# Expert gate and up products with the weights as the stationary operand

**Trace summary.** One profiled execution on the slowest core, in us unless ns is written; L12 is line 12 of the kernel. 1 busy time (PEld: TensorE's weight loads), 2 busy tenths in 40 slices (PEclk: granted clock), 3 DMA queues, 4 the chain that ended last, 5 costly groups with the idle time before them and its releaser, 6 DMA issues.

```text
span 2783.5 us, 33502 instructions
## 1 busy us (share of the span) xinstructions
PE 2659.3 (96%) x12878; PEld 2232.6 (80%) x12878; DVE 1657.3 (60%) x1999; ACT 1342.9 (48%) x1447; POOL 220.2 (8%) x247
## 2 busy tenths in 40 slices
PE   6999999997998399999999999999999999999997
PEld 4888888887886388888888888888888888888886
DVE  4465465624326576666666666667666666666666
ACT  5233332322343255555555555555555555555555
POOL 2011010101110100000000000000000000000010
PEclk7999999999999599999999999999999999999999
DMA  4000000116532556676676676666667667667666
GB/s 147 16 27 28 23 32 19 35 39 216 177 114 91 212 211 237 229 246 234 237 243 231 234 249 225 234 236 239 238 232 243 234 236 247 228 232 255 220 237 258
DMA packets 64021, 509.58 MB, mean 183 GB/s; under 512 B 7600, under 2 KB 8240, under 8 KB 39376
## 3 DMA queue, kind: packets, MB, share of 16 engines
q1 hardware_dynamic: 46224, 449.41, 44.5%
q0 software_dynamic: 17728, 59.24, 7.1%
HBM read 471.21 MB, written 37.75 MB: 183 GB/s over the span
## 4 chain that ended last, share of the span: by engine, by line
PE 65%; DVE 1%; DMA 0%; POOL 0%; issue 0%; ACT 0%; DVEq 0%; POOLq 0%
PE s_bank L1689 12%; PE s_bank L1688 12%; PE p_bank L1691 12%; PE s_bank L1690 12%; PE p_bank L1692 12%; PE etb L1668 1%; PE etb L1669 1%; DMA xp<-ffn_in,next_token 0%; DVE ew_raw L1523 0%; POOL xs L1341 0%; DVE where L974 0%; DVE table L975 0%; DVE best L973 0%; DVE x_parts L1563 0%; DVE table L1544 0%
## 5 line engine op out<-in xcount | busy, mean ns | idle before, releaser
L1556 DVE TENSOR_TENSOR big_lo<-ew_raw,big_hi 128x4096 fp32r<-128x4096 f32 x192 | 849.5, 4425 | 403.3 <-ACT big_hi L1401 403.2
L1401 ACT CAST big_hi<-ew_raw 128x4096 fp32r<-128x4096 f32 x192 | 698.3, 3637 | 75.7 <-PE p_bank L1692 58.2
L1688 PE MATMUL s_bank<-big_hi,x_parts 128*128 128x512 f32 x1024 | 403.3, 394 | 1.4 <-DVE x_parts L1565 1.4
L1689 PE MATMUL s_bank<-big_hi,x_parts 128*128 128x512 f32 x1024 | 399.4, 390 | 0.0
L1690 PE MATMUL s_bank<-big_lo,x_parts 128*128 128x512 f32 x1024 | 399.1, 390 | 0.0
L1691 PE MATMUL p_bank<-big_hi,x_parts 128*128 128x512 f32 x1024 | 399.1, 390 | 0.0
L1692 PE MATMUL p_bank<-big_lo,x_parts 128*128 128x512 f32 x1024 | 398.8, 389 | 0.0
L61 PE MATMUL bank<-big_hi,w_hi 128*128 128x512 f32 x576 | 235.2, 408 | 2.0 <-PEq L120 1.9
L63 PE MATMUL bank<-big_hi,w_lo 128*128 128x512 f32 x576 | 226.0, 392 | 0.0
L62 PE MATMUL bank<-big_lo,w_hi 128*128 128x512 f32 x576 | 225.4, 391 | 0.0
L1691 PEld LDWEIGHTS p_bank<-big_hi,x_parts 128*128 128x128 f32 x1024 | 192.5, 188 | 40.7
(11 more groups left out here) (255 smaller groups left out, 3733.6 us busy)
## 6 DMA issues: line engine op xcount, KB each, us to landing
ew_raw<-in_expert_weights SPq DMA_DIRECT2D x192, 2048.0 KB, 7.7
w_raw<-in_w_heads SPq DMA_DIRECT2D x48, 256.0 KB, 2.9
tab<-in_tables POOLq DMA_DIRECT2D x20, 512.0 KB, 5.3
x_in<-in_x SPq DMA_DIRECT2D x12, 512.0 KB, 4.6
x_d<-in_x POOLq DMA_DIRECT2D x12, 512.0 KB, 4.8
residual<-x_d POOLq DMA_DIRECT2D x12, 512.0 KB, 2.9
ffn_in<-h_d POOLq DMA_DIRECT2D x12, 512.0 KB, 2.9
ew_raw<-residual SPq DMA_DIRECT2D x12, 512.0 KB, 5.4
```

The costliest lines, as they stand in the source:

```text
L1401: nc.scalar.copy(w_hi[:, c % RING], raw[:, c % RAW]).then_inc(hi_done, 1)
L1556: nc.vector.tensor_tensor(w_lo[:, c % RING], raw[:, c % RAW], w_hi[:, c % RING].bitcast(F32), ALU.subtract).then_inc(lo_done, 1)
L1688: nc.tensor.matmul(s_bank[i][:], operand[:, t, S_HI], hi, start=a, stop=False)
L1689: nc.tensor.matmul(s_bank[i][:], operand[:, t, S_LO], hi, start=False, stop=False)
```

**Old kernel.**

| | before |
|---|---|
| median of 3 runs | 2783.36 us (2783.2 to 2784.57) |
| the profiled execution, its own time | 2785.26 us |
| its span in the profile | 2783.5 us, granted TensorE clock 0.978 |
| busy TensorE matmul / weight load | 2659.3 us (96%) / 2232.6 us (80%) |
| busy VectorE / ScalarE / GpSimd | 1657.3 us (60%) / 1342.9 us (48%) / 220.2 us (8%) |
| in 1900 to 2010 us (expert layer) | TensorE busy 110.0 of 110 us, granted clock 1.00, DMA share 0.68, 238 GB/s |

**Task.**

```python
affinity = jax.nn.softmax((xt @ w_router).astype(jnp.float32), axis=-1)
g, idx = lax.top_k(affinity.T, cap)          # cap = 64 (prompt), 128 (sample)
xe = xt[idx]                                 # d = 1024
he = jax.nn.silu(jnp.einsum("ecd,edf->ecf", xe, w_gate)) * jnp.einsum("ecd,edf->ecf", xe, w_up)   # f = 2048
ye = jnp.einsum("ecf,efd->ecd", he, w_down) * g[..., None]
out = jnp.zeros_like(xt).at[idx.reshape(-1)].add(ye.reshape(-1, d))
```

**Change tried.** A chunk of the gate and up phase now holds 256 gate columns and 256 up columns. Each 128 x 128 weight tile is the stationary operand: the high part meets 384 moving columns (192 high and 192 low token columns), the low part meets 256 (the 192 high ones and 64 more). The four 128-wide tiles f of a chunk fill four PSUM banks; two sets of four banks take turns, and the h turn and the old banks lie inside them. ScalarE copies the low column sums out of PSUM, VectorE adds the high ones, and h is already transposed. The host lays the weights out to match.

```diff
-        s_bank = [pb(f"s_bank{i}", [P, BLK]) for i in range(2)]
-        p_bank = [pb(f"p_bank{i}", [P, BLK]) for i in range(2)]
-        tb = [pb(f"etb{i}", [P, 2, CAP]) for i in range(TB)]
+        set_a = pb("up_banks_a", [P, 4, BLK])
+        set_b = pb("up_banks_b", [P, 4, BLK])
+        up_banks = (set_a, set_b)
+        s_bank = (set_a[:, 0], set_b[:, 2])
+        p_bank = (set_a[:, 1], set_b[:, 3])
+        tb = [bank[:, 0:2 * CAP].rearrange("p (i c) -> p i c", i=2)
+              for bank in (set_a[:, 2], set_a[:, 3], set_b[:, 0], set_b[:, 1])]
...
+        S_HI, S_LO = slice(0, CAP_S), slice(CAP, CAP + CAP_S)
+        ALL_HI, ALL_LO = slice(0, CAP), slice(CAP, 2 * CAP)
+        WITH_LOW = slice(0, 2 * P)
...
             @block.scalar
...
+                def lower(e, c, first):
+
+                    if first:
+                        act.wait_ge(chunk_done, e * CHUNKS + c + 1 + RING)
+                    else:
+                        act.wait_ge(gates_done, e * UPS + c + 1)
+                    nc.scalar.copy((ups_low if first else gates_low)[:], up_banks[c % 2][:, first:first + 2, ALL_LO])                        .then_inc(lowered, 1)
+
+                def silu(e, c):
+                    act.wait_ge(summed, (e * UPS + c) * 2 + 1)
+                    nc.scalar.activation(gates[:], gates[:], ACT.Silu).then_inc(silu_ready, 1)
+
+                def h_high(e, c):
+                    act.wait_ge(product_made, e * UPS + c + 1)
+                    nc.scalar.copy(h[:, 2 * c:2 * c + 2, ALL_HI], ups[:]).then_inc(h_hi_done, 1)
...
                 def body(e, more):
                     for c in range(CHUNKS):
+                        if c == UPS:
+                            h_high(e, UPS - 2)
+                            lower(e, UPS - 1, 2)
+                            silu(e, UPS - 1)
                         if c + 2 < CHUNKS:
                             split(e, c + 2)
...
+                        if c < UPS:
                             if c >= 2:
+                                h_high(e, c - 2)
+                            if c >= 1:
+                                lower(e, c - 1, 2)
+                                silu(e, c - 1)
+                            lower(e, c, 0)
+                        elif c == UPS:
+                            h_high(e, UPS - 1)
...
             @block.vector
...
+                    def add(c, first):
+
+                        dve.wait_ge(lowered, (e * UPS + c) * 2 + 1 + (first > 0))
+                        total, less = (ups, ups_low) if first else (gates, gates_low)
+                        return nc.vector.tensor_tensor(total[:], up_banks[c % 2][:, first:first + 2, ALL_HI], less[:], ALU.add)
+
+                    def multiply(c):
+                        if c >= 1:
+                            dve.wait_ge(h_lo_done, e * UPS + c)
+                        then(add(c, 2))
+                        dve.sem_inc(summed, 1)
+                        dve.wait_ge(silu_ready, e * UPS + c + 1)
+                        nc.vector.tensor_tensor(ups[:], ups[:], gates[:], ALU.mult).then_inc(product_made, 1)
+                        dve.wait_ge(product_made, e * UPS + c + 1)
+
+                    def h_low(c):
+                        dve.wait_ge(h_hi_done, e * UPS + c + 1)
+                        pair = slice(2 * c, 2 * c + 2)
+                        for cols, at in ((S_HI, H_S_LO), (slice(CAP_S, CAP), H_P_LO)):
+                            last = nc.vector.tensor_tensor(h[:, pair, at], ups[:, :, cols], h[:, pair, cols].bitcast(F32),
+                                                           ALU.subtract)
+                        last.then_inc(h_lo_done, 1)
 
                     for c in range(CHUNKS):
+                        if c == UPS:
+                            h_low(UPS - 2)
+                            multiply(UPS - 1)
                         if c + 2 < CHUNKS:
                             split(e, c + 2)
                         elif more:
                             split(e + 1, c + 2 - CHUNKS)
...
+                        if c < UPS:
+                            if c >= 2:
+                                h_low(c - 2)
+                            if c >= 1:
+                                multiply(c - 1)
+                            add(c, 0).then_inc(summed, 1)
+                        elif c == UPS:
+                            h_low(UPS - 1)
...
             @block.tensor
...
-                def turn_h(e, b):
-                    pe.wait_ge(taken, e * GROUPS_E + 2 * b + 4)
-                    for r in range(2):
-                        turn(hs, hp, r, 2, e * TURNS + FIRST + 2 * b + r)
-
-                def chunk(c, operand, tiles, i, start, stop, pause=None):
...
+                def up_chunk(e, c):
+
+                    for f in range(4):
+                        if c >= 2 and f % 2 == 0:
+                            pe.wait_ge(summed, (e * UPS + c - 2) * 2 + 1 + f // 2)
+                        elif c == f // 2 and f % 2 == 0:
+                            pe.wait_ge(down_read, 2 * e + c + 1)
+                        out = up_banks[c % 2][:, f]
+                        for k in range(KT):
+                            cols = slice(f * P, (f + 1) * P)
+                            hi, lo = w_hi[:, c % RING, k, cols], w_lo[:, c % RING, k, cols]
+                            if k == KT - 1:
+                                nc.tensor.matmul(out[:, WITH_LOW], lo, x[:, k, WITH_LOW], start=False, stop=False,
+                                                 skip_group_check=True)
+                            last = nc.tensor.matmul(out[:, 0:2 * CAP], hi, x[:, k], start=k == 0, stop=k == KT - 1,
+                                                    skip_group_check=True)
+                            if k < KT - 1:
+                                nc.tensor.matmul(out[:, WITH_LOW], lo, x[:, k, WITH_LOW], start=False, stop=False,
+                                                 skip_group_check=True)
+                        if f == 1:
+                            last.then_inc(gates_done, 1)
+                    last.then_inc(chunk_done, 1)
...
                 def body(e, more):
...
+                    for c in range(UPS, CHUNKS):
+                        half, part = (c - UPS) // 2, c % 2
                         pe.wait_ge(lo_done, e * CHUNKS + c + 1 + RAW)
+                        pe.wait_ge(h_lo_done, e * UPS + (UPS if part else UPS // 2))
                         if part == 0:
...
+                        down_chunk(c, half, part)
...
```

More of the change, by code:

```diff
@@ L342, in heads_phase @@
         mask_loaded = sem("mask_loaded")
-        lb_step, lb_exp = sem("lb_step"), sem("lb_exp")
+        lb_exp = sem("lb_exp")
         bank_filled = [sem(f"bank_filled{i}") for i in range(BANKS)]
@@ L455, in _ @@
                     if ev == ("proj", 0, G):
-                        act.wait_ge(lb_step, 1)
+                        act.wait_ge(dve_step, 1)
                         nc.scalar.activation(lbw[:, 1], lbw[:, 0], ACT.Exp).then_inc(lb_exp, 1)
@@ L541, in _ @@
                 dve.wait_ge(mask_loaded, 16)
-                nc.vector.tensor_tensor(lbw[:, 0], lb[:], lb[:], ALU.subtract).then_inc(lb_step, 1)
+                step(nc.vector.tensor_tensor(lbw[:, 0], lb[:], lb[:], ALU.subtract))
                 dve.wait_ge(lb_exp, 1)
@@ L1226, in experts_phase @@
         FT = FF // P
[L1227 to L1230, removed]
+        UPS = 2 * (FF // BLK)
+        TURNS = KT // 2
+        STEPS_E = UPS + 2
         FIRST = KT // 2
@@ L1239, in experts_phase @@
         h = sb("h_parts", [P, FT, 2 * CAP], F32R)
-        HALF = BLK // 2
-        silu_s, silu_p = sb("silu_s", [CAP_S, BLK]), sb("silu_p", [P, HALF])
+        gates, ups = sb("gates", [P, 2, CAP]), sb("ups", [P, 2, CAP])
+        gates_low, ups_low = sb("gates_low", [P, 2, CAP]), sb("ups_low", [P, 2, CAP])
         low = sb("low", [P, BLK])
-        hs, hp = sb("hs", [CAP_S, BLK]), sb("hp", [P, HALF])
         chosen_gate, chosen_token = table[0:ROWS, BLK:BLK + CAP_S], table[0:ROWS, BLK + CAP_S:BLK + 2 * CAP_S]
@@ L1261, in experts_phase @@
         silu_ready = sem("silu_ready")
-        taken = sem("taken")
+        gates_done, lowered, summed, product_made = sem("gates_done"), sem("lowered"), sem("summed"), sem("product_made")
+        h_hi_done, h_lo_done, down_read = sem("h_hi_done_e"), sem("h_lo_done_e"), sem("down_read")
         step = sem("dve_step_f")
@@ L1280, in experts_phase @@
         out_halves = outs[0].rearrange("t (f d) -> (t f) d", f=2)
-        nw_loaded, eps_set = sem("nw_loaded"), sem("eps_set_f")
+        nw_loaded = sem("nw_loaded")
         rows_loaded = [sem(f"r_loaded{j}") for j in range(CH)]
@@ L1289, in row_tile @@
             return raw[:, t // CH].rearrange("p k n -> p (k n)")[:, t % CH * D:(t % CH + 1) * D]
-        first_rows_asked = sem("first_rows_asked")
         pool_passed = sem("pool_passed")
-        S_HI, P_BOTH, S_LO = slice(0, P), slice(P, 2 * P), slice(2 * P, 3 * P)
```

(109 more changed lines are left out.)

**Outcome.** The kernel now needs 0.85% more time.

The kernel after takes 2808.82 us (2807.57 to 2809.84) against 2783.66 us before in the same runs: a ratio of 1.0085, 95% interval 1.0072 to 1.0097: slower, by 25.2 us between the two medians. The profiled execution spans 2807.9 us; its granted clock is 0.978, as before.

What follows compares the result with a forecast made beforehand. TensorE was taken to bound the kernel where the change acts. 2783 us before, + 41 for more matmuls, - 42 for turns of h removed, + 24 for stalls, gave 2806 us, range 2755 to 2915.

Steps and rivals of the forecast that it cites:

- The wait: First down product of each expert: TensorE stalls about 1.5 us for the last h tiles' low part, 16 times, +24 us.
- More matmuls for the same columns: Gate and up chunks: 64 matmuls instead of 40, 13 ns belonging to each, +0.32 us times 128 chunks, +41 us.
- The rival, that the gap goes with the columns: Gate and up chunks: the 13 ns follow columns, chunks keep 9.06 us, time 2765 us; no chance of its own given.
- The load hidden: Gate and up chunks: a weight load is expected to hide even behind 256 columns (107 ns).
- Loads and columns that share one rate: Gate and up chunks: 640 rows in 226.6 ns, a pair costs 317 ns, time about 2905 us; no chance given.
- The turns of h gone: TensorE's path: 128 turns of h removed, 0.33 us each, 42 us won.
- The balance: Whole kernel, without the stall: +41 us for more matmuls against -42 us for the removed turns of h.

**Why the prediction was right.**

The forecast was 2806 us, slower, as the sum of three terms; 2808.8 us was measured against 2783.7 us before, slower by a ratio of 1.0085 (1.0072 to 1.0097).

The main cause of the slowdown is one new wait of TensorE in each expert: the second down chunk needs the low part of the last h tiles, and the new program makes it behind the split of weight chunk 10 on ScalarE and VectorE. With only these h steps put ahead of that split (the reordered kernel below), the kernel took 2781.7 us, 0.9984 (0.9974 to 0.9993) of the kernel before: the loss is gone.

- **The wait.** Forecast: h ready 10.5 us after the last up chunk, a down chunk of 9.06 us in between, 1.5 us of stall in 16 experts, 24 us. The trace of after shows h ready 10.8 us after it and 16 waits of 25.2 us in all. Counted from start to start, about 1.84 us are lost each time: h comes 0.3 us later than forecast, and the second matmul behind the wait follows the first after 0.34 us in place of 0.227, which was not in the term. From the first down matmul to the last the kernel after takes 1756.9 us (1035.1 to 2792.0) and the reordered one 1727.0 us (1035.2 to 2762.2): 30 us, so the term was right in its mechanism and 6 us small. Of these 30 us 27.1 are left between the two whole times.
- **More matmuls for the same columns.** Forecast: the 13 ns that a 512-column matmul takes over its columns at the 2.4 GHz level (granted clock 1.00) belong to each matmul, so that a chunk of 64 takes 9.39 us and not 9.06. The trace of after has 9.39 us. With the kernel before cut into twice the matmuls on the same columns, the pitch was 0.120 us for 256 columns against 0.2266 for 512: again 13 ns each. The rival, that the gap goes with the columns, which would have given 2765 us, is thereby out. Every matmul here has a weight load of its own, so no run tells whether the 13 ns are the matmul's or its load's. One reading was loose: the 45 matmuls behind the 0.2266 us were called one chunk, but a chunk has 40 and the first five belong to the chunk ahead; the pace is the same across that border.
- **The load hidden.** Forecast: a weight load hides behind 256 columns although its record is 0.19 us long, because two loads had started 0.11 us apart. A stream of nothing but 256-column matmuls, each with its load, ran at 0.120 us, so the load sets no slower pace and the 0.19 us record is not the pace. Loads and columns that share one rate, which the forecast put at 317 ns for a pair of 384 and 256 columns and 2905 us, are out with the 293 ns measured. The Trainium skill, "TensorE: Matmul & The Clock Gate", section "LDWEIGHTS (loading the stationary operand)", gives columns / 1.2 in ns, an estimate of 107 ns for the 128 columns here. The 0.11 us between loads and the 0.120 us pitch agree with it. The same page of the Trainium skill, section "Back-to-back issue gap", has columns / 2.4 + 2.5 ns for an isolated matmul, 216 and 109 ns for 512 and 256 columns as an estimate. The fp32r streams here took 226.6 and 120 ns, and the measurement decides.
- **The turns of h gone.** Forecast: 128 turns (the transposes of h on TensorE) of 0.33 us, 42 us won. With eight turns more in each expert the kernel after took 2849.9 us, and the stretch from its first down matmul to its last 39.5 us more for 120 of them, 0.329 us each.
- **The balance.** Between more matmuls and no turns the forecast left 1 us of gain. The reordered kernel, which has both and no wait, needs 1727.0 us from the first down matmul to the last against 2766.1 - 1034.6 = 1731.5 us before: 4.5 us of gain. A pair of turns among 512-column matmuls cost a little more than the 0.66 us of the sum, as the matmuls behind it are slow at first (0.31 us from the first to the second). From the last matmul ahead of such a pair, at 1909.60 us in the kernel before, to the seventh behind it, at 1911.88, are 2.28 us, where seven steps of 0.2266 take 1.59 us: 0.69 us for the pair. For the some 60 pairs of the stretch that is 2 us of the 3.5 that were missed, an estimate from this one place; the rest stays open.

The lines behind these stretches, each with the first and last start of the matmuls of one down line, are of the kernel before and then of the reordered one; the third fence is TensorE's timeline of the kernel before behind a pair of turns.

```profile
L1688 PE MATMUL s_bank<-big_hi,h_parts x512: 389/389/478, 1034.6 to 2765.2; 128*128 128x512 f32 x171
...
L1692 PE MATMUL p_bank<-big_lo,h_parts x512: 387/389/393, 1035.5 to 2766.1; 128*128 128x512 f32 x171
```

```profile
L1717 PE MATMUL up_banks_a<-big_hi,h_parts x256: 389/389/397, 1035.2 to 2743.2; 128*128 128x512 f32 x128
...
L1721 PE MATMUL up_banks_b<-big_lo,h_parts x256: 387/389/395, 1055.6 to 2762.2; 128*128 128x512 f32 x128
```

```profile
1910.41 0.48 PE L1688 MATMUL s_bank<-big_hi,x_parts 128*128 128x512 f32 x1
1910.72 0.40 PE L1689 MATMUL s_bank<-big_hi,x_parts 128*128 128x512 f32 x1
...
1911.88 0.40 PE L1689 MATMUL s_bank<-big_hi,x_parts 128*128 128x512 f32 x1
```

The two misses, 6 us on the wait and 3.5 us on the balance, have opposite signs. That the total came out closer than its terms is luck.

**What to carry to other kernels.**

When operands swap roles at equal columns, count matmuls as well as columns: here each extra one cost 13 ns, 24 in a chunk ate the 42 us that leaving out the turns had won. Then look at the seams between phases, not the steady state: a short product that the next phase needs at once should go ahead of a long prefetch on the same engine, where the program fixes the order. Moving it, with no work removed, was worth 1% of the kernel here.

**What the runs showed that was not expected.**

- With each gate and up matmul of the kernel before cut in two (836 matmuls and transposes in an expert, counted from the code, where before has 516 and after 684), TensorE stood idle ahead of the first matmul of most experts, for 1.45 us in one place, 14 times and 20.3 us in all, put down to "issue". The kernels before and after show no such wait there. The profile has one thing that goes with it: the DMA queue of the instructions moved far more in this run than in the kernel before (packets, MB, share), and from 1100 to 2600 us, where that queue is silent in the kernels before and after, it moves packets in every expert. That TensorE waits for its instructions there is an inference, not tried. The first line is of this run, the second of the kernel before.

```profile
q8 instruction: 176, 2.88, 0.4%
```

```profile
q8 instruction: 45, 0.74, 0.1%
```

- After a pause or a group of turns the matmuls don't fall into their pace at once: 0.34 us between the first two after the wait in the kernel after, where 0.227 is the rule. A wait of 1.57 us in the list of waits cost about 1.84 us: 0.11 us of the difference is this slow start, and 0.16 us is that the list counts from the recorded end of the last matmul, 0.39 us after its start.
